# Half-length transforms, paired attention heads and earlier filters in the mixer stage of a two-block transformer kernel

**Profile.** The page is one execution under the profiler, slowest core; times in us unless marked ns, Lnnn a source line. Parts: engine busy times, 40 slices in busy tenths (PEclk is TensorE's granted clock), DMA queues, the critical chain, the costliest instruction groups (busy, mean ns, idle before and its releaser), DMA issues.

```text
span 2359.8 us, 24426 instructions
## 1 busy us (share of the span) xinstructions
PE 2221.9 (94%) x10246; PEld 1795.0 (76%) x10246; DVE 784.3 (33%) x1151; ACT 865.0 (37%) x1264; POOL 875.2 (37%) x363
## 2 busy tenths in 40 slices
PE   7999999999998999799999979977699999999998
PEld 5877778877677768688888856766588887788886
DVE  3001113923312435521021055365622234633201
ACT  4235554535423433443133232333332223333321
POOL 3432224532333524344444413332244434444442
PEclk9999999999898999899999979999899999999999
DMA  4322232322423423333323212321133322332321
GB/s 157 99 63 108 94 110 82 107 72 80 171 100 127 149 96 114 114 106 98 98 89 99 88 66 85 121 73 46 62 93 104 96 74 82 101 103 90 107 92 51
DMA packets 61987, 228.22 MB, mean 97 GB/s; under 512 B 6996, under 2 KB 7508, under 8 KB 61366
## 3 DMA queue, kind: packets, MB, share of 16 engines
q1 hardware_dynamic: 61878, 226.67, 29.1%
HBM read 224.54 MB, written 2.10 MB: 96 GB/s over the span
## 4 chain that ended last, share of the span: by engine, by line
PE 88%; DVE 6%; ACT 4%; issue 1%; DMA 1%; POOL 0%; DVEq 0%; SPq 0%; ACTq 0%
PE bank L245 16%; PE bank L247 16%; PE bank L246 16%; PE bank L1252 4%; PE bank L1253 4%; PE bank L1251 4%; PE bank L266 2%; PE bank L267 2%; PE bank L268 2%; PE bank L284 2%; PE bank L285 2%; PE bank L286 2%; PE bank L527 1%; DMA raw<-in_stream_dram 1%; PE bank L331 1%
## 5 line engine op out<-in xcount | busy, mean ns | idle before, releaser
L225 POOL TENSOR_TENSOR wlo<-raw,whi 128x1024 fp32r<-128x1024 f32 x359 | 875.0, 2443 | 1450.5 <-ACT whi L220 1450.3
L245 PE MATMUL bank<-hhi,whi 128*128 128x512 f32 x1432 | 566.0, 395 | 3.8 <-DVE gu L2124 2.0
L247 PE MATMUL bank<-hhi,wlo 128*128 128x512 f32 x1432 | 560.2, 391 | 0.0
L246 PE MATMUL bank<-hlo,whi 128*128 128x512 f32 x1432 | 560.0, 391 | 0.0
L220 ACT ACTIVATE whi<-raw 128x1024 fp32r<-128x1024 f32 x359 | 377.3, 1054 | 487.4 <-PE bank L1253 198.5
L245 PEld LDWEIGHTS bank<-hhi,whi 128*128 128x128 f32 x1432 | 270.8, 189 | 64.5 <-issue 7.5
L246 PEld LDWEIGHTS bank<-hlo,whi 128*128 128x128 f32 x1432 | 270.6, 189 | 56.9 <-issue 1.5
L247 PEld LDWEIGHTS bank<-hhi,wlo 128*128 128x128 f32 x1432 | 270.4, 189 | 56.9
L1251 PE MATMUL bank<-ff_uhi,whi 128*128 128x512 f32 x256 | 99.6, 389 | 0.0
L1252 PE MATMUL bank<-ff_ulo,whi 128*128 128x512 f32 x256 | 99.6, 389 | 0.0
L1253 PE MATMUL bank<-ff_uhi,wlo 128*128 128x512 f32 x256 | 99.6, 389 | 0.0
(11 more groups left out here) (493 smaller groups left out, 3524.1 us busy)
## 6 DMA issues: line engine op xcount, KB each, us to landing
raw<-in_stream_dram SPq DMA_DIRECT2D x407, 512.0 KB, 3.5
x<-in_xT_dram SPq DMA_DIRECT2D x4, 512.0 KB, 5.7
resid<-in_xT_dram SPq DMA_DIRECT2D x1, 2048.0 KB, 7.4
out_dram<-result SPq DMA_DIRECT2D x4, 512.0 KB, 2.7
na_bias<-in_rpb_dram SPq DMA_DIRECT2D x1, 1792.0 KB, 7.4
x_mem<-in_memT_dram SPq DMA_DIRECT2D x1, 1024.0 KB, 4.7
ctx<-in_ctxT_dram SPq DMA_DIRECT2D x1, 1024.0 KB, 6.5
consts<-in_consts_dram SPq DMA_DIRECT2D x1, 640.0 KB, 10.4
```

Source lines behind the costliest of these rows:

```text
L225: q.e.tensor_tensor(wlo[c % SLOTS][:], raw[c % SLOTS][:], whi[c % SLOTS][:].bitcast(F32), ALU.subtract).then_inc(*lo_made.up(*NAMES[c]))
L245: e.matmul(out, wh[:, w], hi[:, k, 0:cols], start=(k == 0), stop=False)
L246: e.matmul(out, wh[:, w], lo[:, k, 0:cols], start=False, stop=False)
L247: i = e.matmul(out, wl[:, w], hi[:, k, 0:cols], start=False, stop=(k == KT - 1))
```

**Timings so far.**

- median of three runs: 2360.37 us
- profiled execution: 2361.62 us
- its span: 2359.8 us
- TensorE busy: 2221.9 us, 94% of the span, 10246 matmuls
- VectorE busy: 784.3 us, 33%
- ScalarE busy: 865.0 us, 37%
- GpSimd busy: 875.2 us, 37%
- chain that ended last: TensorE 88%, VectorE 6%, ScalarE 4%, issue 1%, DMA 1%

**Reference program.**

```python
def fourier_mixer(u):                       # four groups of 64 channels
    ug = u.reshape(B, L, FNET_GROUPS, -1)
    return jnp.fft.fft2(ug, axes=(1, 3), norm='ortho').real

def long_conv(z, hf, hb, skip):             # hf, hb: 512 x 256
    k = jnp.concatenate([hf, jnp.zeros((1, C)), hb[1:][::-1]], axis=0)
    zf, kf = jnp.fft.rfft(z, n=2 * L, axis=1), jnp.fft.rfft(k, axis=0)
    return jnp.fft.irfft(zf * kf[None], n=2 * L, axis=1)[:, :L] + skip * z

def hyena_mixer(u, p):
    v, x1, x2 = jnp.split(depthwise_conv(u, ...), 3, axis=-1)
    h = hyena_filters(L, p)                 # two sine layers, then a projection, a window, a norm
    z = v
    for n, gate in enumerate((x1, x2)):
        z = gate * long_conv(z, h[:, n, 0], h[:, n, 1], skip[n])
    return z

def neighbourhood_attention(q, k, v, k_ctx, v_ctx, rpb):   # 4 heads of 64, 8 rows x 64 columns
    s_nb = q.k * scale + bias               # 512 keys, columns outside the window hidden
    s_cx = q.k_ctx * scale                  # 256 context keys
    prob = softmax(concatenate([s_nb, s_cx]))
    return p_nb @ v + p_cx @ v_ctx
```

**Change tried.**

- The spectra, the Fourier and the Hyena transforms split positions into halves, form sums and differences of them, and use matrices of half the size. The plan has 12 chunks in place of 24 for them. The Hyena skip moves into the spectrum as an added row.
- Attention takes 8 steps, each with both heads of a pair: queries and keys of a head are the 64 partitions of its half, without the zero-padded query copies; the query scale moves into the projection's copy.
- The first filter layer comes before the projection's first tile, the second after its first four; the spectra come before the attention values. The Fourier mixer overlaps the first attention step, and the Hyena parts have new places in the steps.

The core of the diff:

```diff
-    def spectrum_pe(q, name, hi, lo):
...
-    def spectrum_dve(q, name, dst):
-        for n in range(2):
-            q.wait_ge(*used.at(name, n))
-            q.wait_ge(*fl_act.at("scale"))
-            for f in range(2):
-                q.e.tensor_tensor(dst[:, 2 * n + f, :], bank[2 * n + f][:], kt_[:], ALU.mult).then_inc(*fl_dve.up(name, n, f))
-                take(fl_dve, name, n, f)
...
+    def spectrum_pe(q, name, b0, hi, lo):
...
+        for f in range(2):
+            for odd in range(2):
+                b = b0 + 2 * f + odd
                 q.wait_ge(*emptied(b))
+                fill(b, name, f, odd)
+                for t in range(2):
+                    k = 2 * odd + t
                     w = slice((f * TT + k) * P, (f * TT + k + 1) * P)
+                    e.matmul(bank[b][:], wh[:, w], hi[:, k, :], start=(t == 0), stop=False)
                     e.matmul(bank[b][:], wh[:, w], lo[:, k, :], start=False, stop=False)
+                    i = e.matmul(bank[b][:], wl[:, w], hi[:, k, :], start=False, stop=(t == 1))
+        i.then_inc(*used.up(name))
+
+    def spectrum_dve(q, name, b0, dst):
+        e = q.e
+        q.wait_ge(*used.at(name))
+        q.wait_ge(*fl_act.at("scale"))
+        for f in range(2):
+            be, bo = b0 + 2 * f, b0 + 2 * f + 1
+            if f == 0 and name == "spec_sin":
+                q.wait_ge(*fl_dve.at("spec_cos", "odd", 1))
+            e.tensor_tensor(fse[f][:], bank[be][:], kt_[:], ALU.mult).then_inc(*fl_dve.up(name, "e", f))
+            take(fl_dve, name, f, 0)
+            e.tensor_tensor(fso[f][:], bank[bo][:], kt_[:], ALU.mult).then_inc(*fl_dve.up(name, "o", f))
+            take(fl_dve, name, f, 1)
+            q.wait_ge(*fl_dve.at(name, "o", f))
+            if name == "spec_cos":
+                q.wait_ge(*got["skip"].at("in"))
+                e.scalar_tensor_tensor(fse[f][:], skip[:], 0.5 / S, fse[f][:], ALU.mult, ALU.add).then_inc(*fl_dve.up(name, "skip", f))
+                q.wait_ge(*fl_dve.at(name, "skip", f))
+                e.tensor_tensor(dst[:, f, :], fse[f][:], fso[f][:], ALU.add).then_inc(*fl_dve.up(name, "even", f))
+                e.tensor_tensor(dst[:, 2 + f, :], fse[f][:], fso[f][:], ALU.subtract).then_inc(*fl_dve.up(name, "odd", f))
+            else:
+                e.tensor_tensor(dst[:, f, :], fse[f][:], fso[f][:], ALU.add).then_inc(*fl_dve.up(name, "even", f))
+                e.tensor_tensor(dst[:, 2 + f, :], fso[f][:], fse[f][:], ALU.subtract).then_inc(*fl_dve.up(name, "odd", f))
...
     def proj_pe(q):
         filters = filters_pe(q)
         norm_tokens.spread(q)
+        next(filters)
         for i in range(14):
             if i == 0:
                 group_unit(q, [("proj", n) for n in range(4)], hhi, hlo, norm_tokens.tile)
-            if i >= 3:
-                next(filters, None)
+                next(filters)
             if i in (5, 7):
                 pool_mix_pe(q, (i - 5) // 2)
             if i >= 4:
+                next(filters, None)
                 tile_unit(q, ("proj", i), slot_bank("proj", i), hhi, hlo)
+        spectrum_pe(q, "spec_cos", 0, fsh, fsl)
+        spectrum_pe(q, "spec_sin", 4, fdh, fdl)
         for n in range(2):
             rows_unit(q, ("nv", n), 0, TT, hhi, hlo, 4 * n, MIX)
-        spectrum_pe(q, "spec_cos", fsh, fsl)
-        spectrum_pe(q, "spec_sin", fdh, fdl)
...
     def proj_dve(q):
...
+        next(filters)
+        next(filters)
         for i in range(14):
-            if i >= 3:
-                next(filters, None)
             if i in (5, 7):
                 pool_scale_dve(q, (i - 5) // 2)
+            if i >= 4:
+                next(filters, None)
             if i in (3, 5):
                 pool_windows_dve(q, (i - 3) // 2)
             if HY <= i < NQ:
...
-        spectrum_dve(q, "spec_cos", kr)
-        spectrum_dve(q, "spec_sin", ks_)
+        for _ in filters:
+            pass
+        for i in range(2):
+            fold_dve(q, i, pj[:, FNET + i, 0:256], pj[:, FNET + i, 256:512], fpq[i], pj_act.at("p", FNET + i), fn_dve, "pq")
+        spectrum_dve(q, "spec_cos", 0, kr)
+        spectrum_dve(q, "spec_sin", 4, ks_)
+        hyena_fold_dve(q, 0)
...
+    def fold_dve(q, i, first, second, dst, ready, signal, name):
+
+        q.wait_ge(*ready)
+        q.e.tensor_tensor(dst[:, 0:256], first, second, ALU.add)
+        q.e.tensor_tensor(dst[:, 256:512], first, second, ALU.subtract).then_inc(*signal.up(name, i))
+
+    def fnet_in_pe(q):
         q.wait_ge(*got["cs64"].at("in"))
         for tt in range(TT):
+            q.wait_ge(*fn_dve.at("pq", 1))
             q.wait_ge(*emptied(4 + tt))
             fill(4 + tt, "fnet in", tt)
             for i in range(2):
+                ins = q.e.matmul(bank[4 + tt][:, i * 256:(i + 1) * 256], fpq[i][:, tt * P:(tt + 1) * P], cs64[:], start=(i == 0), stop=(i == 1),
                                  skip_group_check=True)
             ins.then_inc(*fn_pe.up("in", tt))
...
+    def fnet_pe(q):
...
         for s in range(2):
+            wh, wl = begin("fnet", s)
+            q.wait_ge(*lo_made.at("fnet", s))
+            q.wait_ge(*fn_dve.at("lo", TT - 1))
+            for i in range(2):
+                if s == 0:
+                    q.wait_ge(*emptied(i))
+                    fill(i, "fnet", i)
+                cs = slice(i * 256 + s * P, i * 256 + (s + 1) * P)
+                for odd in range(2):
+                    out = bank[i][:, odd * 256:(odd + 1) * 256]
+                    for t in range(2):
+                        w, k = slice(t * 512 + odd * 256, t * 512 + (odd + 1) * 256), 2 * odd + t
+                        e.matmul(out, fvh[:, k, cs], wh[:, w], start=(s == odd == t == 0), stop=False, skip_group_check=True)
+                        e.matmul(out, fvl[:, k, cs], wh[:, w], start=False, stop=False, skip_group_check=True)
+                        ins = e.matmul(out, fvh[:, k, cs], wl[:, w], start=False, stop=(s == t == 1), skip_group_check=True)
+            ins.then_inc(*used.up("fnet", s))
...
+    def hyena_fold_dve(q, o):
+        if o == 0:
+            q.wait_ge(*used.at("spec_sin"))
             q.wait_ge(*pj_dve.at("short", HY + 5, 2))
+        for i in range(2):
+            z = pj[:, HY + i, :]
+            fold_dve(q, i, z[:, 0:256], z[:, 511:255:-1], hpq[:, i, :], hy_dve.at("z", 0, 1) if o else pj_dve.at("short", HY + 1, 2), hy_dve, f"pq{o}")
...
+    def hyena_forward_pe(q, o):
...
+            for odd in range(2):
+                b, src = 2 * odd + m, (m + odd) % 2
+                q.wait_ge(*emptied(b))
+                fill(b, "z spectrum", o, b)
                 for f in range(2):
+                    out = bank[b][:, f * MIX:(f + 1) * MIX]
+                    for t in range(2):
+                        at = (2 * (2 * odd + f) + t) * P
+                        w = slice(at, at + P)
+                        e.matmul(out, wh[:, w], zh[:, src, t, :], start=(f == t == 0), stop=False, skip_group_check=True)
+                        e.matmul(out, wh[:, w], zl[:, src, t, :], start=False, stop=False, skip_group_check=True)
+                        ins = e.matmul(out, wl[:, w], zh[:, src, t, :], start=False, stop=(t == 1), skip_group_check=True)
+            ins.then_inc(*used.up("hy", o, part))
...
+    def hyena_product_dve(q, o, odd, m):
+
+        e, cs, fs = q.e, slice(o * MIX, (o + 1) * MIX), slice(2 * odd, 2 * odd + 2)
+        one, other = (bank[2 * odd + (m + n) % 2][:].rearrange("p (f c) -> p f c", f=2) for n in range(2))
+        q.wait_ge(*used.at("hy", o, "dif"))
+        if odd or m:
+            before = (0, 0) if not odd else (0, 1) if not m else (1, 0)
+            q.wait_ge(*hy_dve.at("lo", o, *before))
+        q.wait_ge(*fl_dve.at("spec_sin", "odd", 1))
+        e.tensor_tensor(yt[m][:], one, kr[:, fs, cs], ALU.mult)
+        e.tensor_tensor(t2[:], other, ks_[:, fs, cs], ALU.mult).then_inc(*hy_dve.up("parts", o, odd, m))
+        if m:
+            take(hy_dve, "z spectrum", o, 2 * odd)
+            take(hy_dve, "z spectrum", o, 2 * odd + 1)
+        q.wait_ge(*hy_dve.at("parts", o, odd, m))
+        e.tensor_tensor(yt[m][:], yt[m][:], t2[:], ALU.subtract if m else ALU.add).then_inc(*hy_dve.up("y", o, odd, m))
+        q.wait_ge(*hy_act.at("yh", o, odd, m))
+        e.tensor_tensor(yl[odd][m][:], yt[m][:], yh[odd][m][:].bitcast(F32), ALU.subtract).then_inc(*hy_dve.up("lo", o, odd, m))
+
+    def hyena_product_act(q, o, odd, m):
+        q.wait_ge(*hy_dve.at("y", o, odd, m))
+        q.e.activation(yh[odd][m][:], yt[m][:], ACT.Copy).then_inc(*hy_act.up("yh", o, odd, m))
+
+    def hyena_back_pe(q, o, odd):
+
+        e, name = q.e, ("hy", o, ("even", "odd")[odd])
+        wh, wl = begin(*name)
+        q.wait_ge(*lo_made.at(*name))
+        q.wait_ge(*hy_dve.at("lo", o, odd, 1))
+        for i in range(2):
+            if not odd:
+                q.wait_ge(*emptied(i))
+                fill(i, "hy", o, i)
+            cs = slice(i * P, (i + 1) * P)
+            for m in range(2):
```

(281 more changed lines are left out.)

349 lines of the change are left out of this document (111 added, 238 removed).

**Forecast.** In the mixers a chain of waits between engines was taken to set the pace, VectorE its largest part. Savings of 11 (spectra) + 47 (attention with Hyena) + 5 (filters) = 63 us gave 2297 us, range 2276 to 2324.

**After the run.** Change in run time: -2.7%.

The changed kernel takes 2294.97 us, the median of four runs (2293.95 to 2296.95); the kernel before, run beside it, 2360.03. The ratio is 0.9726 (95% interval 0.9709 to 0.9743), 65 us less. The profiled execution took 2294.15 us, its span is 2292.3 us.

What follows compares the result with a forecast made beforehand.

Steps and rivals of the forecast that it cites:

- Spectra, 11 us: Spectra ahead of the attention: TensorE runs them back to back and 48 of 96 matmuls are dropped, 11 us less.
- The attention, 166 us for 16 steps against 84 for eight double ones: Attention steps: 10.4 us each before, Hyena between them; double steps 10.5 us each; with Hyena 119 in place of 166, 47 less.
- the 5.4 reckoned: VectorE's softmax work in one double step: 4.9 us, about 5.4 with the small operations.
- Hyena, 35 us beside the double steps: Hyena products, partly hidden behind the exponentials, with sums, splits and ends add about 35 us to the eight double steps.
- 84 + 35 = 119: Mixer stage after the change: eight double steps 84 us, Hyena about 35, so 119 in place of 166.
- The halving of the Hyena's transforms from 45 to 22 us: Hyena transforms on TensorE: about 45 us becomes 22, but inside the attention's chain, not beside it.
- Filters, 5 us: Filters ahead of the projection fill some of the stall there, VectorE being busy 21 of 40 us: 5 us less.
- Fourier, nothing: Fourier mixer loses half its columns and overlaps the first step, but extra operations stand ahead of that step: nothing counted.
- The way to be slower, double steps of 20 us: Double steps wait out both heads' exponentials and divisions; with Hyena 195 us, time near 2373; slower given 0.03.

**Why the prediction was right in its sum and wrong in its parts.**

The forecast was 2297 us; the time is 2295. The total was right by misses that cancel, which is luck.

The main cause of the measured outcome is the Hyena convolutions: they cost 82 us in the old kernel and 13 in the new one, measured by leaving them out of each (2277.3 and 2282.4 us). The attention with its steps is 16 us slower without Hyena, and the spectra are 11 us shorter, 5 us net; 70 less 5 is the 65 us of the change. (This sum holds by construction, since its terms come from the same four times.)

Two parts of the 70 us were measured, in different kernels, so they need not add up. The halved transforms give 16 to 17: leaving half of the Hyena matmuls out of the old kernel gave 17 us, and issuing the new transforms' matmuls twice cost 18, 16 of them in the attention steps. The place of Hyena in the new steps is worth 46: run behind the steps, with the same operations, it costs 59 us (2341.4) and not 13. If the old Hyena's 82 us were its cost by itself, 23 us would be a shorter Hyena and 46 its place. That is an estimate: the old Hyena was not run behind the old steps, and of what was cut from it in its old places 17 of 22 us of matmuls and 8.5 of 11 us of VectorE's products showed, so part of it was hidden there too. What else is in the 70 us was not separated, the eight weight chunks fewer among it.

Hiding is not all of the 46 us. Over seven steps TensorE's lines for the attention were busy for 44 us with Hyena among them and for 52 us in the bare steps: the mean granted clock over these intervals was 0.83 in the one and 0.71 in the other. How much of these 8 us shortens the chain was not separated.

- *Spectra, 11 us.* Right: 21.9 us became 10.7, back to back on TensorE.
- *The attention, 166 us for 16 steps against 84 for eight double ones.* This step failed. It credited the gain to fewer trips round the attention's chain, with Hyena somewhere inside. Without Hyena the old steps are 4.9 us apart, so sixteen take 79 us, and eight double ones, 13.0 apart, take 104: by itself the paired attention is slower. The mis-sized term is what stands between VectorE's operations. VectorE was busy for 5.1 us a step (35.91 us over seven), near the 5.4 reckoned, but the rest of the chain took 7.9 us and not 5.1. TensorE's clock is a part of it: twelve transposes took 2.82 us in the bare steps and 1.47 directly behind Hyena matmuls. And the old order already ran one head's scores under another's softmax.
- *Hyena, 35 us beside the double steps.* Mis-sized on the other side: 13. With the eight bare steps' 104 us that makes 117, next to the forecast's 84 + 35 = 119.
- *The halving of the Hyena's transforms from 45 to 22 us, counted as nothing because they lie inside the attention's chain.* Wrong for the old kernel, where 17 us of the 22 showed, and mostly wrong for the new one, where 18 of the 29 us of doubled Fourier and Hyena matmuls showed.
- *Filters, 5 us.* Not gained: from the projection's start to the spectra it is 126.1 us, and before the change it was 125.1 to the values that then stood there. The filters finished earlier, but their sums held ScalarE from 1462 to 1475 us (9.5 us of waiting and two copies), with the next weight chunk behind them. TensorE stood idle for 4.9 us, and then had a granted clock of 0.50 until 1486 us. With that wait moved behind one copy the stretch took 120.0 us and the kernel 2288.9, so the gain was there and was given back.
- *Fourier, nothing.* Near enough: from the end of spectra and values to the first value product it is 24.9 us, 27.7 before.
- *The way to be slower, double steps of 20 us.* They are 13.0 us apart bare and 14.7 with Hyena (102.9 us over seven intervals).

**What to carry to other kernels.**

When two pieces of work share a stage, the distance between steps says nothing about either: leave one out of the old kernel before crediting a change to the other. A chain that waits longer can be the better host, as here: the paired attention is slower by itself (104 us against 79), and the stage is faster because Hyena adds only 13 us to it. And work moved ahead in an engine's fixed order takes its waits along; what stands behind it there (here a weight chunk) can give the gain back.

**What the runs showed of the hardware.**

Operations of VectorE with two SBUF inputs took longer beside GpSimd's operations. In the changed kernel's timeline four sums and differences of 128x256 took about 2.57 us each while GpSimd made four low parts, and the same operation took 0.42 us later, with GpSimd idle:

```profile
1477.51 2.57 DVE L1654 TENSOR_TENSOR fn_pq<-proj 128x256 f32<-128x256 f32 x1
...
1510.03 0.42 DVE L1654 TENSOR_TENSOR hy_pq<-proj 128x256 f32<-128x256 f32 x1
...
1476.29 11.04 POOL L225 TENSOR_TENSOR wlo<-raw,whi 128x1024 fp32r<-128x1024 f32 x4 [18.82 <-ACT whi L220]
```

The Trainium skill, "SBUF — State Buffer", section "SBUF: two separate sides", says that the two engines share a port pair which one holds for a whole instruction while the other blocks, for a VectorE operation with two SBUF inputs against a GpSimd operation that reads SBUF; the 2.57 and 0.42 us agree.

Two heads on the halves of the array ran side by side. The four score matmuls of a double step took 1.13 us at a granted clock of 1.00, and the two of one old head 1.12:

```profile
1577.59 1.13 PE L1856 MATMUL bank<-proj 64*128 64x512 f32 x4
...
1573.68 1.12 PE L1830 MATMUL bank<-proj,na_q 128*128 128x512 f32 x2
```

The Trainium skill, "TensorEngine Tiling (Array Packing)", section "Overview", gives up to 2x for a contraction of 64 or less; these scores reach it. The value products in alternating order gain as much: 24 of two heads took 1.46 us (1578.65 to 1580.11 us), and twelve of one old head 1.45 (1572.23 to 1573.68 us). With one head's behind the other's the 24 took 2.39 us; over eight steps the order was worth 6.6 us.
